# Half-width stationary operands in a chunked recurrence, and its block inversion with the two heads one above the other and turned in transpose mode

**Profile.** The page is one execution under the profiler, slowest core; times in us unless marked ns, Lnnn a source line. Parts: engine busy times, 40 slices in busy tenths (PEclk is TensorE's granted clock), DMA queues, the critical chain, the costliest instruction groups (busy, mean ns, idle before and its releaser), DMA issues. The chain is left out here.

```text
span 954.0 us, 19616 instructions; the slowest of 8 cores (937.9 to 954.0 us)
## 1 busy us (share of the span) xinstructions
PE 854.0 (90%) x8006; PEld 777.0 (81%) x8006; DVE 543.8 (57%) x1086; ACT 391.6 (41%) x749; POOL 193.9 (20%) x401
## 2 busy tenths in 40 slices
PE   6999998998288977998999899899999799999995
PEld 5899987998255536888888788789999699999994
DVE  6833584777555127766644443246676866666443
ACT  5412352534312415565333223237445544444441
POOL 4311121122500341544433433000000200000001
PEclk9999997999669989999999789699999899999998
DMA  6514241442300111211121120313456266555551
GB/s 174 148 42 159 83 142 39 139 136 90 112 14 13 30 51 44 58 40 49 33 51 32 32 68 19 114 50 128 155 177 190 76 205 186 184 178 170 189 172 45
DMA packets 58389, 95.87 MB, mean 101 GB/s; under 512 B 27542, under 2 KB 34422, under 8 KB 58172
## 3 DMA queue, kind: packets, MB, share of 16 engines
q1 hardware_dynamic: 57916, 93.56, 32.1%
q0 software_dynamic: 384, 1.07, 0.4%
HBM read 81.35 MB, written 12.47 MB: 98 GB/s over the span
## 5 line engine op out<-in xcount | busy, mean ns | idle before, releaser
L87 PE MATMUL pr_u_ps<-pr_h_hi,pr_whi 128*128 128x258 f32 x456 | 135.7, 298 | 4.6 <-DVE pr_wlo L1148 2.8
L87 PE MATMUL fi_b<-en_h_hi,en_whi 128*128 128x256 f32 x448 | 129.0, 288 | 6.5 <-DVE en_h_lo L2541 5.5
L87 PE MATMUL pr_u_ps<-pr_h_lo,pr_whi 128*128 128x258 f32 x456 | 130.8, 287 | 0.0
L87 PE MATMUL pr_u_ps<-pr_h_hi,pr_wlo 128*128 128x258 f32 x456 | 130.7, 287 | 0.0
L197 DVE TENSOR_TENSOR en_wlo<-spare,en_whi 128x1024 fp32r<-128x1024 f32 (+1 forms) x100 | 119.3, 1197 | 17.6 <-ACT en_whi L192 14.5
L87 PE MATMUL fi_b<-en_h_hi,en_wlo 128*128 128x256 f32 x448 | 127.4, 284 | 0.0
L87 PE MATMUL fi_b<-en_h_lo,en_whi 128*128 128x256 f32 x448 | 127.3, 284 | 0.0
L192 ACT ACTIVATE en_whi<-spare 128x1024 fp32r<-128x1024 f32 (+1 forms) x100 | 102.8, 1031 | 23.0 <-PE fi_b L87 23.0
L87 PEld LDWEIGHTS pr_u_ps<-pr_h_hi,pr_whi 128*128 128x128 f32 x456 | 88.6, 194 | 7.5 <-DVE pr_wlo L1148 3.7
L87 PEld LDWEIGHTS fi_b<-en_h_hi,en_whi 128*128 128x128 f32 x448 | 86.4, 193 | 7.7 <-issue 6.9
L87 PEld LDWEIGHTS pr_u_ps<-pr_h_hi,pr_wlo 128*128 128x128 f32 x456 | 88.6, 194 | 0.7 <-issue 0.5
(11 more groups left out here) (348 smaller groups left out, 1959.8 us busy)
## 6 DMA issues: line engine op xcount, KB each, us to landing
spare<-w_rest SPq DMA_DIRECT2D x92, 512.0 KB, 4.3
pr_w<-w_in SPq DMA_DIRECT2D x21, 512.0 KB, 4.5
uT<-branches SPq DMA_DIRECT2D x9, 512.0 KB, 2.9
pp_work<-xT SPq DMA_DIRECT2D x16, 258.0 KB, 3.6
blocks_a<-rf_abk SPq DMA_DIRECT2D x12, 256.0 KB, 2.4
spare<-w_rest SPq DMA_DIRECT2D x8, 384.0 KB, 3.6
blocks_a<-rw_abk SPq DMA_DIRECT2D x8, 256.0 KB, 2.5
rf_abk<-uT SPq DMA_DIRECT2D x13, 128.0 KB, 2.6
```

Source lines behind the costliest of these rows:

```text
L87: mm = pe.matmul(out, w[a](k), x[b](k), start=start and k == 0 and part == 0, stop=stop and k == kt - 1 and part == 2)
```

**Timings so far.**

| what | before |
|---|---|
| median of 3 runs | 961.22 us |
| profiled execution, span of the slowest core | 954.0 us |
| TensorE busy, whole span | 854.0 us (90%) |
| VectorE, ScalarE, GpSimd busy | 543.8, 391.6, 193.9 us |
| TensorE busy, 440 to 480 us and 480 to 520 us | 38.20 and 36.95 of 40 us, granted clock 1.00 |
| TensorE granted clock, 540 to 550 us and 600 to 615 us | 0.50 |
| GpSimd busy, 510 to 515, 515 to 520, 520 to 525 us | 1.03, 0.58, 3.84 us |
| GpSimd busy, 540 to 545, 545 to 550 us | 0.00, 2.45 us |
| GpSimd busy, 575 to 580, 580 to 585 us | 0.00, 3.83 us |

**Computes.**

```python
def step(S, inp):
    r_t, w_t, k_t, v_t, a_t, b_t = inp
    sa = jnp.einsum('bhvk,bhk->bhv', S, a_t)
    S = S * w_t[:, :, None, :] + sa[..., None] * b_t[:, :, None, :] + v_t[..., None] * k_t[:, :, None, :]
    return S, jnp.einsum('bhvk,bhk->bhv', S, r_t)
...
for d, rev in enumerate((False, True)):
    y = y + rwkv7_scan(hs(r), hs(decay[:, :, d]), hs(k_dir[:, :, d]), hs(v), -kk, kk * hs(a[:, :, d]), rev)
```

**Change tried.** Three things change. In the scan, each product with a stationary operand of 128 columns is made as two products with 64 stationary columns, which write the upper and the lower 64 partitions of the result; the update of the state now computes only the two diagonal 64x64 blocks, where before it computed all of the 128x128. In the levels, `T` lies with the two heads one above the other on the partitions, so that both directions share a bank pair, VectorE and ScalarE take both in one instruction, and the turning of `X` into `Z` (and of `Zd` into `X`) is a transposition of 128x128 in place of four 64x64 products with the identity. To feed that layout the gather of solved blocks from DRAM is issued as eight transfers in place of four in each step, and ScalarE copies the last `Z` blocks from SBUF in a part of their own. Where the diff leaves out the removed lines of a long block, they stand in the functions above.

```diff
-                    src = blocks_z[m, d, rr].rearrange("h b (j i) -> (b j) h i", i=BLOCK)
-                    sp.dma_start(Zc_s[rr][:, 2 * d:2 * d + 2, :], src).then_inc(z_in, 16)
+                    for h in range(2):
+                        src = blocks_z[m, d, rr, h].rearrange("(q b) (j i) -> (b j) q i", q=2, i=BLOCK)
+                        sp.dma_start(Zc_s[rr][half(h), 2 * d:2 * d + 2, :], src).then_inc(z_in, 16)
...
-            T = [[a.sb(f"T{i}{d}", [P, P]) for d in D2] for i in R2]
+            T = [a.sb(f"T{i}", [P, 2, P]) for i in R2]
...
-            INV = [[a.ps(f"INV{i}{d}") for d in D2] for i in R2]
+            INV = [a.ps(f"INV{i}", [P, 2 * 4 * P])[:, :].rearrange("p (b n) -> p b n", b=2) for i in R2]
+
+            T_PS = lambda i, q, d: INV[i][:, q, d * HD:(d + 1) * HD]
+            X_PS = lambda i, h, d: INV[i][:, h, P + d * HD:P + (d + 1) * HD]
+            Z_PS = lambda i, d: INV[i][:, d, 2 * P:3 * P]
+            by_half = lambda t: t.rearrange("p d (q n) -> p d q n", q=2)
+            sides = lambda t, at: t[:, :, at:at + P].rearrange("p b (d n) -> p d b n", d=2)
...
-                                if n == END - 1 and r >= SZ:
+                                act.wait_ge(pe_level.sem, pe_level.value(m, f"Z{n}_{i}"))
+                                act_level.done(act.activation(Zd[r % SZ][:, :, :], INV[i][:, :, 2 * P:3 * P], ACT.Copy), m, f"Z{n}_{i}")
+                        if part == "T" and n == END:
+
+                            for i in R2:
+                                r = 2 * m + i
+                                if r >= SZ:
                                     act.wait_ge(pe_scan.sem, pe_scan.value(r - SZ, "u_1"))
...
+                                act.wait_ge(act_level.sem, act_level.value(m, f"Z{n - 1}_{i}"))
+                                for h in R2:
+                                    for q in map(half, R2):
+                                        ins = act.activation(Z[r % SZ][q, :, head(h)][:, :, q], Zd[r % SZ][half(h), :, q], ACT.Copy)
+                                act_level.done(ins, m, f"last_{i}")
...
+                            if part == "T":
+                                if m == 0 and n == 0 and i == 0:
+                                    dve.wait_ge(tables_in, TABLES)
+                                dve.wait_ge(pe_level.sem, pe_level.value(m, f"T{n}_{i}"))
+                                if n == END:
+                                    ins = dve.tensor_copy(T[i][:, :, 0:HD], INV[i][:, :, 0:HD])
+                                else:
+                                    mask = level_s[:, :, n, :] if own(r) else level_s[:, 0:1, n, :].broadcast_to([P, 2, HD])
+                                    ins = dve.tensor_tensor(by_half(T[i][:, :, :]), sides(INV[i], 0),
+                                                            mask.unsqueeze(2).broadcast_to([P, 2, 2, HD]), ALU.mult)
+                                dve_level.done(ins, m, f"T{n}_{i}")
+                            if part == "X":
+                                dve.wait_ge(pe_level.sem, pe_level.value(m, f"X{n}_{i}"))
+                                xs = X[r % SZ][:, :, :].rearrange("p d (h n) -> p d h n", h=2)
+                                dve_level.done(dve.tensor_tensor(xs, sides(INV[i], P), xs, ALU.add), m, f"X{n}_{i}")
+                            if part == "end":
+                                dve.wait_ge(pe_level.sem, pe_level.value(m, f"Z{n}_{i}"))
+                                dve.wait_ge(act_level.sem, act_level.value(m, f"last_{i}"))
+                                for d in D2:
+                                    first, second = quarters(r, d)
+                                    ins = dve.tensor_copy(heads(Z[r % SZ][first, d, :])[:, :, second],
+                                                          INV[i][first, :, P + d * HD:P + (d + 1) * HD])
+                                dve_level.done(ins, m, f"Z{n}_{i}")
...
                             for d in D2:
-                                for h in range(2):
-                                    for q in map(half, R2):
-                                        mm = pe.matmul(FR[0][q, half(2 * d + h)], Zd[r % SZ][q, d, half(h)], id_s[q, q], start=True, stop=True)
+                                mm = pe.transpose(FR[0][:, head(d)], Zd[r % SZ][:, d, :], id_s[:, :])
                         pe_turn.done(mm, r, what)
...
+                            x_of = lambda d, h: X[r % SZ][:, d, half(h)]
+                            z_of = lambda d, q: Zd[r % SZ][:, d, half(q)]
+                            if part == "T":
+                                if n:
+                                    pe.wait_ge(act_level.sem, act_level.value(m, f"Z{n - 1}_{i}"))
+                                else:
+                                    pe.wait_ge(act_turn.sem, act_turn.value(r, "X"))
+                                    if m:
+                                        pe.wait_ge(dve_level.sem, dve_level.whole(m))
+                                for other in R2 if n < END else ():
+                                    for d in D2:
+                                        for q in R2:
+                                            h = q ^ other
+                                            mm = pe.matmul(T_PS(i, q, d)[half(h), :], ab(r, d, h)[half(q), half(q)], x_of(d, h)[half(q), :],
+                                                           start=True, stop=True)
+                                for d in D2 if n == END else ():
+                                    first, second = quarters(r, d)
+                                    for h in R2:
+                                        mm = pe.matmul(INV[i][half(h), d, 0:HD], ab(r, d, h)[first, second], x_of(d, h)[first, :],
+                                                       start=True, stop=True)
+                                done(mm, f"T{n}_{i}")
+                            if part == "X":
+                                pe.wait_ge(dve_level.sem, dve_level.value(m, f"T{n}_{i}"))
+                                for other in R2:
+                                    for d in D2:
+                                        for q in R2:
+                                            h = q ^ other
+                                            mm = pe.matmul(X_PS(i, h, d)[half(q), :], z_of(d, q)[half(h), :], T[i][half(h), d, half(q)],
+                                                           start=True, stop=True)
+                                done(mm, f"X{n}_{i}")
+                            if part == "Z":
+                                pe.wait_ge(dve_level.sem, dve_level.value(m, f"X{n}_{i}"))
+                                for d in D2:
+                                    mm = pe.transpose(Z_PS(i, d), X[r % SZ][:, d, :], id_s[:, :])
+                                done(mm, f"Z{n}_{i}")
...
-                                if carried(r):
-                                    pe.matmul(state_ps(r, d), x(r, d, "a"), S(r, d), start=True, stop=False)
+                                for t in range(2) if carried(r) else ():
+                                    pe.matmul(state_ps(r, d)[half(t), :], x(r, d, "a")[:, half(t)], S(r, d), start=True, stop=False)
                                 for h in range(2):
-                                    mm = pe.matmul(state_ps(r, d)[:, half(h)], ak(r, d, h), v(h), start=not carried(r),
-                                                   stop=h == 1 or not carried(r))
+                                    for t in range(2):
+                                        mm = pe.matmul(state_ps(r, d)[half(t), half(h)], ak(r, d, h)[:, half(t)], v(h),
...
-                                    mm = pe.matmul(solved_ps(r, d)[:, half(h)], Z[r % SZ][:, d, head(h)], p_s[d][:, half(h)],
-                                                   start=True, stop=True)
+                                    for t in range(2):
+                                        mm = pe.matmul(solved_ps(r, d)[half(t), half(h)], Z[r % SZ][:, d, head(h)][:, half(t)],
+                                                       p_s[d][:, half(h)], start=True, stop=True)
...
-                                    pe.matmul(Y, x(r, d, "r"), S(r, d), start=True, stop=False)
+                                    for t in range(2):
+                                        pe.matmul(Y[half(t), :], x(r, d, "r")[:, half(t)], S(r, d), start=True, stop=False)
                                     for h in range(2):
-                                        pe.matmul(Yh(h), ak(r, d, 2 + h), v(h), start=False, stop=False)
+                                        for t in range(2):
+                                            pe.matmul(Yh(t, h), ak(r, d, 2 + h)[:, half(t)], v(h), start=False, stop=False)
                                 if n == 3:
...
-                                        mm = pe.matmul(Yh(h), ab(r, d, 2 + h), u(h), start=False, stop=h == 1)
```

(89 more changed lines are left out.)

**Forecast.** The prediction took the loop of GpSimd's solving and SyncE's queue, about 27 us a step, as the bound. From 961 us it added 14 for the gather and subtracted 11 of TensorE savings: 964 us, 80% range 946 to 977.

**Outcome.** New time over old: 1.0174, so slower.

The kernel became slower: 972.63 us median of four runs (971.35 to 982.52) against 961.81 us (961.22 without its run of 1007.78 us); the ratio is 1.0174, 95% interval 1.0131 to 1.0217. By the medians, without that run, the change costs 11.4 us (1.2%), by the ratio 1.7%: both say slower, and its exact size is known no better than that.

A forecast was written before the change was run, and what follows sets the result against it.

The forecast's parts named there:

- the steps are set not by TensorE but by GpSimd's solving and SyncE's queue: In the recurrence, solving (11.7 us) plus transfers and waiting (15.7 us) make about 27 us a step, without TensorE work.
- strongest counter-case: In the early steps TensorE's order of work holds the loop; half its saving in eight steps, 25 us, comes through: 945 us.
- One reading: In the loop, the solver's starts lie 26 to 28 us apart nearly all the way from about 384 to 547 us.
- halves of 64 columns overlap: In TensorE's products, a pair of 64-column halves takes perhaps 200 ns in place of 298.
- TensorE's work was to fall: In each step TensorE loses 6 to 7 of its 24 us; inside the loop this becomes waiting for Zd.
- The savings that reach the end: Outside the loop, TensorE's gain shortens the time: about 2 us in the first step, 9 us behind the last solution.
- the price of the gather: In SyncE's queue, eight transfers at 0.48 us of issue each add 1.6 to 1.9 us a turn, 13 to 15 us.
- the three chances: For the whole kernel's time: faster 0.36, within half a per cent 0.23, slower 0.41.

**Why the prediction missed the size of the slowdown.**

The main cause: the new layout makes the gather of solved blocks eight transfers in place of four in each step, all from SyncE's one queue, and that queue is part of the loop that sets the length of a step. A gather takes 5.0 us of issue in place of 1.9. This part alone, put into the kernel before, made it 986.6 us against 960.0, a ratio of 1.0296; with half of the eight transfers issued from ScalarE's queue the changed kernel took 956.6 us, 0.9949. TensorE is busy for 61.7 us less (792.3 against 854.0), but that gives back only 1.2% (from 1.0296 to 1.0174).

Point by point:

- The prediction held that the steps are set not by TensorE but by GpSimd's solving and SyncE's queue. That was right, and this is what a busy share of 90% hides. The kernel before with only its gather changed has 850 us of TensorE work and the changed kernel 792, and the seven intervals between the starts of their last eight gathers are the same, 216.7 and 217.1 us. With the halves of 64 stationary columns put into the kernel before, and nothing else, TensorE had 27 us less work, and the intervals stayed (200.6 us against 197.8). The prediction's strongest counter-case, that TensorE's order of work holds the loop in the early steps and 25 us of its saving come through, didn't happen. One reading was too even: the starts of solving were taken as 26 to 28 us apart, and in the five intervals from about 385 us on they lay 25 to 30 us apart.
- It held that halves of 64 columns overlap. That was right, and they cost less than forecast: a product took 2 x 149 = 298 ns, its two halves 4 x 45 = 180 ns, where 200 were forecast. The Trainium skill, "TensorEngine Tiling (Array Packing)", Key Properties, states that different tiles can load weights and multiply in parallel; the 45 ns a record fit that, though no run timed one half alone. TensorE's work was to fall by 6 to 7 us in each of ten steps, and fell by 61.7 us in all.
- The savings that reach the end were forecast at 11 us, 9 of them behind the last solution. Measured, the halves alone took 7 us off the kernel before (0.65%), and took 0.67% off the kernel with the new levels and gather. The new levels seem to add 0.55%, but that isn't clear of the noise. In the profiles the stretch from the start of the last gather to the end of the span is 360.1 us before (954.0 - 593.9) and 353.0 after (969.6 - 616.6), 7 us less. So this term was about right in its sum, while the part that the levels have in it isn't shown.
- The step that failed is the price of the gather, a term of the sum that was sized too small. It was forecast at 0.48 us of issue for each added transfer, the figure of the old ones, which fill 128 partitions, so 1.6 to 1.9 us a step and 14 us in all. The new transfers fill 64 partitions each, and one takes 0.59 us (median) and starts 0.63 us behind the one ahead of it. All eight are dearer, not only the four added. A step pays 5.0 - 1.9 = 3.1 us; over eight steps that is 25 us, and the part alone measured 26.6 us. With this term the sum is 961 + 26.6 - 11 = 977 us, where the ratio puts the changed kernel (961 x 1.0174) at 978 and the median at 972.6. So an estimate of 964 us, close to no change, stood for what is a clear slowdown, 1.2% by the medians and 1.7% by the ratio. That it was a slowdown had the largest of the three chances, and the stated range reached up to 977 us, but the sum behind both had 14 us where 27 were due.
- The lower clock of TensorE wasn't the cause. The granted clock fell to 0.50 in the changed kernel's long waits (525 to 535 us in the windows below), but the kernel before with only its gather changed kept a mean clock of 0.93 where the changed one had 0.90, and it has the same intervals and is slower (986.6 us against 972.6).

The windows of the changed kernel around one wait: window, its length, busy time of TensorE, its weight loads, VectorE, ScalarE and GpSimd (records), granted clock, DMA share, GB/s.

```profile
520.00:525.00 5.00, 0.56 (x4) 0.32 (x4) 1.72 (x7) 1.83 (x5) 0.33 (x1) 0.74 0.09 16
525.00:530.00 5.00, 0.13 (x1) 0.16 (x2) 0.00 (x0) 0.00 (x0) 0.88 (x2) 0.50 0.26 62
530.00:535.00 5.00, 5.00 (x68) 4.22 (x68) 0.85 (x2) 1.26 (x3) 0.96 (x3) 0.50 0.23 59
535.00:540.00 5.00, 4.75 (x116) 3.88 (x116) 2.80 (x6) 1.43 (x4) 1.98 (x5) 0.90 0.09 10
```

From 520 to 530 us TensorE had 0.69 us of work while it waited for the next solution. The granted clock was 0.50, that is 1.2 in place of 2.4 GHz, in the second half of that stretch and also from 530 to 535 us, where TensorE was busy throughout again. In the loop there is room for this: TensorE is busy for only 37.0 of the 50 us from 500 to 550. What it costs in the stretch behind the last gather wasn't separated from the rest.

**What to carry to other kernels.**

When an engine is 90% busy and its work is to be cut, look first for a closed loop of other engines with the same period: here the starts of GpSimd's solving were 25 to 30 us apart, with a wait for a transfer ahead of each, and between two of them lay a queue that waited for results of TensorE's chain only three times between 365 and 598 us, for 10.7 us in all. In such a loop a queue's issue time is priced like compute, and a new layout is paid for in transfers before it earns anything in products. Price a transfer by one of its own shape, and put half of them on another queue before giving the layout up. The Trainium skill, "Perfetto Trace Analysis", DMA Optimizations, advises such balancing across the engines that can issue where descriptor generation is the bottleneck; here it took the changed kernel from 972.6 to 956.6 us. Look where the second queue's share comes in that engine's order: in the early steps ScalarE issued its half 1 to 11 us behind SyncE's, and the seven intervals shrank by 11 us where 17.5 us of issue had left SyncE's queue.

**What the runs showed of the hardware.**

- The issue of a transfer isn't a constant of the queue. From DRAM in pieces of 64 bytes, 128 partitions with two pieces each took 467 ns (median), 128 partitions with one piece 429 ns, but 64 partitions with two pieces 592 ns. So half of the destination's partitions with half of the data cost more than all of it. Why this is so wasn't tried.
- Two products with 64 stationary columns, one above the other, took 60% of the time of one with 128 (180 against 298 ns for 64 moving columns). That the two halves load and multiply beside each other fits this; no run here tried a single half alone.
- A float32 transposition of 128x128 by `pe.transpose` takes one record, 11.5 us / 64 = 180 ns, where four 64x64 products with the identity took eight records of 39 ns, 313 ns.
